# One modulation pair in each of the first six RG-LRU steps, and the last two pairs summed inside the output projection

### Which function is being tuned?

```python
silu_c = jax.nn.silu(c)
mod = (silu_c @ w_mod[l] + b_mod[l])[:, None, :]          # 1024 -> 6 * 1024
sh1, sc1, ga1, sh2, sc2, ga2 = jnp.split(mod, 6, axis=-1)
p_lat = modulate(rmsnorm(x, norm1_g[l]), sh1, sc1) @ w_in[l]
...                                                        # S5 and RG-LRU mixers
x = x + ga1 * (jnp.concatenate([s5_lat, lru_lat], axis=-1) @ w_out[l])
hm = modulate(rmsnorm(x, norm2_g[l]), sh2, sc2)
x = x + ga2 * hier_moe(hm, ...)                            # top-2 of 16 experts
return rmsnorm(x, final_g)
```

### Which lines change?

Each of the steps 0 to 5 weighs one pair, pairs 0 to 5. Pairs 6 and 7 (`ga2`) are loaded after the router's weights, into tiles of their own, and weighed in the output projection: pair 6 after `norm` of tile 0, pair 7 after `norm`, `choose` and `take_late` of tile 1. TensorE sums them into bank 6 after the logits of tiles 0 and 1. VectorE takes the sum from the bank after `choose` of tiles 0 and 1, and the transposes of tiles 1 and 2, which write bank 6 too, wait for that. The bias is added there, from one load of 1024 values. The row goes to DRAM by SyncE, and the load of `ga2` into its tile is issued at the end of the projection's loop.

```diff
--- before.py
+++ after.py
@@ -129,6 +129,9 @@
         gq = at(80, 4, SEQ)
         cosn, sinn = [at(40, 8, NCH), at(96, 8, NCH)], [at(45, 8, NCH), at(101, 8, NCH)]
         zT = at(106, 4, SEQ)
+        wpl = [at(96, KD, 256), at(162, KD, 256)]
+        accl = [at(104 + i, 256) for i in range(2)]
+        biasl, rowl = at(134, 1024, parts=1), at(130, 512, parts=1)
         zq = at(118, CH, P)
         p1, p2 = at(122, 8, NL), at(126, 8, NL)
         toep = at(130, QG, P)
@@ -302,8 +305,8 @@
 
 
         NS = 8
-        PAIRS = 8
-        pairs_of = ((0,), (1, 2), (3,), (4, 5), (6,), (7,), (), ())
+        PAIRS, LATE = 6, 2
+        pairs_of = ((0,), (1,), (2,), (3,), (4,), (5,), (), ())
         r_jobs = [("r", m, n) for m in range(4) for n in range(3)]
         u_jobs = [("u", m, n) for m in range(4) for n in range(3)]
         G = [[("G", s_)] for s_ in range(NS)]
@@ -435,11 +438,9 @@
             load_pair(4)
             load_wg(3)
             load_pair(5)
-            load_pair(6)
             sp.wait_ge(job2, place2[("r", 3, 2)] + 1)
             sp.wait_ge(dm_wu, 16)
             sp.dma_start(w_u3, win[:, :, 384:512]).then_inc(dm_wu, 16)
-            load_pair(7)
             load_bcb(0)
             load_bcb(1)
             sp.wait_ge(dm_uw, 16 * 3)
@@ -468,8 +469,6 @@
             sp.wait_ge(y_ready, NQ)
             sp.wait_ge(dm_row, 16 * PAIRS)
             sp.dma_start(rows, mod_dram[0:3].partition_broadcast(P)).then_inc(dm_rows, 16)
-            for h in range(2):
-                sp.dma_start(ga2h[TT * h:TT * h + TT], mod_dram[3, 512 * h:512 * h + 512].partition_broadcast(TT)).then_inc(dm_ga2, 16)
             wov = t["w_out"].rearrange("(k p) n -> p k n", p=P)
             for i in range(4):
                 k0 = OUT_K[2 * i]
@@ -481,6 +480,13 @@
             w1v = t["w1"].rearrange("e (k p) f -> p e k f", p=P)
             w3v = t["w3"].rearrange("e (k p) f -> p e k f", p=P)
             w2v = t["w2"].rearrange("e (k p) d -> p e k d", p=P)
+
+            def load_late(i):
+                n0 = 2 * D + 512 * (PAIRS + i)
+                for b in range(2):
+                    sp.dma_start(wpl[b], wm[:, :, n0 + 256 * b:n0 + 256 * b + 256]).then_inc(dm_pc, 16)
+            sp.dma_start(biasl, t["b_mod"][2 * D + 512 * PAIRS:2 * D + 512 * PAIRS + 1024].unsqueeze(0)).then_inc(dm_pc, 16)
+            load_late(0)
             sp.dma_start(ew1[0], w1v[:, 0]).then_inc(dm_w[0], 16)
             for j in range(CH):
                 sp.wait_ge(S3["mul_ready"], 2 * j + 2)
@@ -491,6 +497,16 @@
                     sp.dma_start(ew3[0], w3v[:, 0]).then_inc(dm_w[0], 16)
                 sp.wait_ge(S3["h2_ready"], 2 * j + 2)
                 sp.dma_start(h2_dram[P * j:P * j + P], h2[:, j]).then_inc(dm_h2, 16)
+                if j == 0:
+                    sp.wait_ge(acc_ready, PAIRS + 1)
+                    load_late(1)
+                if j in (1, 2):
+                    i = j - 1
+                    sp.wait_ge(mrow_ready, MC + i + 1)
+                    sp.dma_start(mod_dram[3:4, 512 * i:512 * i + 512], rowl).then_inc(dm_row, 16)
+            sp.wait_ge(dm_row, 16 * (PAIRS + LATE))
+            for h in range(2):
+                sp.dma_start(ga2h[TT * h:TT * h + TT], mod_dram[3, 512 * h:512 * h + 512].partition_broadcast(TT)).then_inc(dm_ga2, 16)
 
 
             sp.wait_ge(S3["lg_job"], CH)
@@ -1254,6 +1270,26 @@
             me.did(v.tensor_copy(ebase, ebi))
             did(v.tensor_copy(pcol, pci))
 
+            def weigh_late(i):
+
+                dve.wait_ge(dm_pc, 64 * PAIRS + 16 + 32 * (i + 1))
+                for k in range(KD):
+                    for b in range(2):
+                        if k:
+                            dve.wait_ge(dve3, me.n - 1)
+                            me.did(v.scalar_tensor_tensor(accl[b], wpl[b][:, k], silu_c[:, k, 0:1], accl[b], ALU.mult, ALU.add))
+                        else:
+                            me.did(v.tensor_scalar(accl[b], wpl[b][:, k], silu_c[:, k, 0:1], None, ALU.mult))
+                me.wait()
+                v.nop().then_inc(acc_ready, 1)
+
+            def take_late(i):
+
+                dve.wait_ge(mrow_job, MC + i + 1)
+                if i:
+                    dve.wait_ge(dm_row, 16 * (PAIRS + i))
+                v.tensor_tensor(rowl, banks[6][0:1, :], biasl[:, 512 * i:512 * i + 512], ALU.add).then_inc(mrow_ready, 1)
+
             def first_best(x, top_, hot):
 
                 did(v.tensor_reduce(top_, x, AXX, ALU.max))
@@ -1301,6 +1337,8 @@
                 v.nop().then_inc(S3["slots_ready"], 1)
             for j in range(CH):
                 dve.wait_ge(dm_xt[j % 2], 16 * (j // 2 + 1))
+                if j == 6:
+                    dve.wait_ge(dm_row, 16 * (PAIRS + LATE))
                 for h in range(2):
                     c_ = slice(512 * h, 512 * h + 512)
                     dve.wait_ge(S3["out_job"], 2 * j + h + 1)
@@ -1310,6 +1348,10 @@
                 norm(j)
                 if j:
                     choose(j - 1)
+                if j in (1, 2):
+                    take_late(j - 1)
+                if j in (0, 1):
+                    weigh_late(j)
             choose(CH - 1)
             seat(CH - 2)
             seat(CH - 1)
@@ -1629,9 +1671,17 @@
             pe.wait_ge(S3["s5T_ready"], 8)
             pe.wait_ge(hs_done, NQ)
 
+            def late_sum(i):
+                pe.wait_ge(acc_ready, PAIRS + i + 1)
+                for b in range(2):
+                    mm = nc.tensor.matmul(banks[6][0:1, 256 * b:256 * b + 256], onec, accl[b], start=True, stop=True)
+                mm.then_inc(mrow_job, 1)
+
             def router(j):
                 if j:
                     pe.wait_ge(S3["h2T_ready"], 2 * j)
+                if j in (1, 2):
+                    pe.wait_ge(mrow_ready, MC + j)
                 for b in range(2):
                     pe.wait_ge(S3["h2_ready"], 2 * j + b + 1)
                     for k in range(4):
@@ -1683,6 +1733,8 @@
                     project(j, 1)
                 if j:
                     logit_mm(j - 1)
+                if j in (1, 2):
+                    late_sum(j - 1)
             rank(CH - 2)
             rank(CH - 1)
             pe.wait_ge(S3["mul_ready"], 2 * CH)
```

### Where does the old version spend its time?

The page is one execution under the profiler, slowest core; times in us unless marked ns, Lnnn a source line. Parts: engine busy times, 40 slices in busy tenths (PEclk is TensorE's granted clock), DMA queues, the critical chain, the costliest instruction groups (busy, mean ns, idle before and its releaser), DMA issues.

```text
span 1126.1 us, 19620 instructions
## 1 busy us (share of the span) xinstructions
PE 1004.4 (89%) x7222; PEld 620.2 (55%) x7223; DVE 574.9 (51%) x1358; ACT 345.9 (31%) x492; POOL 246.7 (22%) x277
## 2 busy tenths in 40 slices
PE   3799787899999998999997499999999999999980
PEld 2544333346677675445554266666666666666650
DVE  6758696956998977535646222222222222222224
ACT  5537654563444542123332011111111111111114
POOL 3000000114413111001010333333333232424240
PEclk9999988899999999999998599999999999999995
DMA  9922425424342234722324499996673739999528
GB/s 329 337 83 75 159 87 166 130 62 120 61 94 64 59 90 123 274 94 75 113 75 156 172 380 310 324 336 202 210 242 75 242 69 320 332 370 379 170 47 308
DMA packets 110872, 205.91 MB, mean 183 GB/s; under 512 B 10008, under 2 KB 51624, under 8 KB 110448
## 3 DMA queue, kind: packets, MB, share of 16 engines
q1 hardware_dynamic: 93520, 175.66, 45.0%
q0 software_dynamic: 14736, 28.66, 11.4%
q10 hardware_dynamic: 2576, 1.07, 0.5%
HBM read 171.49 MB, written 27.05 MB: 176 GB/s over the span
## 4 chain that ended last, share of the span: by engine, by line
PE 68%; DVE 20%; DMA 6%; ACT 4%; issue 2%; SPq 0%; POOL 0%; DVEq 0%; POOLq 0%; ACTq 0%
PE bank L1743 13%; PE bank L1716 12%; PE bank L1725 12%; PE bank L1660 6%; PE bank L1509 4%; DVE arena L1116 4%; DMA arena<-b_mod 3%; PE bank L1531 3%; PE bank L1615 2%; PE bank L1500 2%; PE bank L1697 2%; PE bank L1546 1%; PE bank L1548 1%; PE bank L1460 1%; DVE arena L1195 1%
## 5 line engine op out<-in xcount | busy, mean ns | idle before, releaser
L869 ACT ACT_TABLE_LOAD x40 | 51.3, 1283 | 401.3 <-PE bank L1716 401.3
L1716 PE MATMUL bank<-arena 128*64 128x256 f32 x1280 | 146.5, 382 | 1.3 <-DVE arena L1343 1.3
L1725 PE MATMUL bank<-arena 128*64 128x128 f32 x2560 | 146.5, 273 | 0.0
L1743 PE MATMUL bank<-arena 128*64 128x512 f32 x640 | 146.2, 598 | 0.0
L1725 PEld LDWEIGHTS bank<-arena 128*64 128x64 f32 x2560 | 142.5, 137 | 5.8
L1375 DVE TENSOR_TENSOR arena<-arena,bank 128x128 f32<-128x128 f32 x80 | 23.0, 287 | 239.1 <-ACT arena L869 186.4
L1716 PEld LDWEIGHTS bank<-arena 128*64 128x64 f32 x1280 | 92.7, 138 | 65.2 <-issue 23.6
L1660 PE MATMUL bank<-arena 128*128 128x512 f32 x256 | 113.3, 596 | 1.5 <-DVE arena L1230 1.5
L619 POOL DMA_INDIRECT arena<-normed_tokens,arena x42 | 43.1, 1026 | 270.2 <-DVE arena L1352 254.2
L1743 PEld LDWEIGHTS bank<-arena 128*64 128x64 f32 x640 | 42.4, 136 | 75.2 <-issue 75.2
L1660 PEld LDWEIGHTS bank<-arena 128*128 128x128 f32 x256 | 47.6, 190 | 56.9 <-issue 54.0
(11 more groups left out here) (296 smaller groups left out, 1450.2 us busy)
## 6 DMA issues: line engine op xcount, KB each, us to landing
arena<-w SPq DMA_DIRECT2D x48, 2048.0 KB, 18.1
arena<-w_mod SPq DMA_DIRECT2D x24, 1024.0 KB, 10.1
arena<-arena SPq DMA_DIRECT2D x16, 288.0 KB, 3.8
arena<-x SPq DMA_DIRECT2D x2, 2048.0 KB, 10.2
arena<-w_out SPq DMA_DIRECT2D x4, 1024.0 KB, 14.6
arena<-x SPq DMA_DIRECT2D x8, 512.0 KB, 4.4
block_output<-arena SPq DMA_DIRECT2D x8, 512.0 KB, 2.9
normed_tokens<-arena SPq DMA_DIRECT2D x8, 512.0 KB, 2.6
```

What stands on the lines that cost most here:

```text
L869: A(sl, banks[0][:, 0:2 * HC], ACT.Silu).then_inc(S4["sl_ready"], 1)
L1716: mm = nc.tensor.matmul(banks[0][TT * g:TT * g + TT, 0:2 * HC], x_block(k), ew1[s_][:, k, 2 * HC * g:2 * HC * g + 2 * HC], start=(k == 0), ...
L1725: mm = nc.tensor.matmul(banks[1 + c][TT * g:TT * g + TT, 0:HC], x_block(k), ew3[s_][:, k, f0:f0 + HC], start=(k == 0), stop=(k == KD - 1))
L1743: mm = nc.tensor.matmul(banks[5][TT * h:TT * h + TT, :], hT[:, c, TT * g:TT * g + TT], ew2[s_][:, 2 * g + c, 512 * h:512 * h + 512], start ...
```

### What were the times without the change?

| | us |
|---|---|
| time, median of 3 (lowest to highest) | 1130.48 (1128.36 to 1130.53) |
| the profiled execution: its own time | 1127.65 |
| its span in the trace | 1126.1 |
| TensorE busy over the span | 1004.4 (89%) |
| VectorE busy over the span | 574.9 (51%) |
| TensorE busy in 107 to 158 us, granted clock | 44.45 of 51, 0.93 |
| TensorE busy in 158 to 209 us, granted clock | 39.24 of 51, 0.83 |
| TensorE busy in 494 to 615 us, granted clock | 115.88 of 121, 0.97 |
| one pair's sum on TensorE (4 matmuls, line 1515) | 1.02 |
| one pair's weighing on VectorE (16 instructions, line 1116) | 6.42 |

### What was predicted before the run?

The prediction took the RG-LRU steps to be bound by VectorE and the pair loads, with TensorE idle in between, and the output projection by TensorE. 1130.5 - 28.4 + 6 gave 1108 us, range 1101 to 1114.

### Did it help?

The edit saved 2.4% of the run time.

| | before | after |
|---|---|---|
| time, median (lowest to highest), us | 1129.65 (1128.36 to 1130.53) | 1103.28 (1100.85 to 1104.19) |
| the profiled execution: its own time | 1127.65 | 1104.19 |
| its span in the trace | 1126.1 | 1102.6 |

The ratio is 0.9764, with a 95% interval of 0.9744 to 0.9784: the change takes 26.4 us off.

A forecast was written before the change was run, and what follows sets the result against it.

The forecast's parts named there:

- Two steps, one with two pairs and the one behind it: RG-LRU steps: each two steps fall from 50.89 to 36.69 us, 14.2 less; two such doubles give 28.4 us.
- a step of 16.86 us without weighing at its end: RG-LRU steps: length of a step without the second pair, taken between lines 1142 of steps 5 and 6.
- one of 19.83 whose load has landed: RG-LRU steps: step 2 with its pair landed in time, 26.69 us less the wait of 6.86.
- The price in the projection: Output projection: two sums and two stalls put into TensorE's order cost about 6 us.
- The two sums: Output projection, TensorE: summing the two late pairs costs 1.02 us each by the table.
- The two stalls: Output projection, tiles 1 and 2: waiting until VectorE takes each late sum costs about 2 us each.
- The second stall: Output projection, tile 2: pair 7's weighing and the taking exceed VectorE's idle 5.22 us, so about 2 us later again.
- The sum: Whole kernel: 1130.5 less 28.4 in the RG-LRU steps plus 6 in the projection gives 1108 us.
- The other side: RG-LRU steps: ScalarE and TensorE's exchange at reduced clock sets the pace; nothing gained, 6 us remain, 1136 us; slower 0.03.

### Why was the prediction right, and where a term was off?

**The main cause.** Steps 1 and 3 of the RG-LRU weighed two pairs. The second pair's load could be issued only when the first was weighed, and the load of the pair behind it only when the second was. Each was waited for: 2.37 us ahead of the second pair and 6.86 ahead of the next, beside 6.42 of weighing. VectorE's timeline of the kernel before, from step 1 (line 1142) to the second pair's weighing (line 1116):

```profile
108.66 1.49 DVE L1142 SCALAR_TENSOR_TENSOR arena<-arena 128x1283 f32<-128x1283 f32 x1
...
124.87 6.42 DVE L1116 SCALAR_TENSOR_TENSOR arena<-arena,small 128x256 f32<-128x256 f32 x16 [2.37 <-DMA arena<-b_mod]
```

With one pair in each step the stretch from step 1 to step 5 went from 101.78 to 73.02 us: 28.76 less, more than the 26.4 us that the medians show, since the output projection takes 3.5 back. Taken apart on the chip, in the kernel before: with the loads of the second pairs and of the pairs behind them left out and the arithmetic kept, the stretch was 18.80 us shorter; with the loads kept and an eighth of the second pairs' arithmetic, 11.15 shorter. And with the same two pairs moved out but two pairs left in steps 1 and 3, the kernel took 1125.45 us and not 1103.28, and the stretch was 8.3 us shorter and not 28.8.

**Two steps, one with two pairs and the one behind it, from 50.89 to 36.69 us.** The forecast took a step of 16.86 us without weighing at its end and one of 19.83 whose load has landed. This held. They took 35.94 and 37.08, together 73.02 against 73.38 forecast. The parts: a step without a second pair takes 16.17 and 17.32 us (16.86 forecast), and one whose pair has landed 19.77 and 19.76 (19.83 forecast); all six loads landed in time. At the end of the first is where the other engines begin to hold VectorE, which waits 0.93 and 2.08 us for ScalarE there. This is why the change gets less than its parts: the loads and the arithmetic taken out one by one give 29.95 us, the 1.76 us of weighing that were left in make it 31.7, and less the 3.0 us of new waits that is 28.7, against the 28.76 of the change.

**Steps 5 and 6, behind the last step with two pairs.** The forecast put these at nothing, and step 5 to step 7 fell from 33.69 to 31.38 us. Before, TensorE had idled 4.79 us inside the gates of step 6, and the 16 gate instructions behind that took 5.40 us; after, it idled 0.84, and the same 16 took 3.10. TensorE's timelines, before and after:

```profile
217.41 5.40 PE L1460 MATMUL bank<-arena 64*64 64x259 f32 x16 [4.79 <-ACT arena L739]
```

```profile
192.02 3.10 PE L1502 MATMUL bank<-arena 64*64 64x259 f32 x16 [0.84 <-ACT arena L755]
```

Both start 6.97 us behind line 1142 or 1158 of step 5. The granted clock was 0.51 in 217.4 to 222.8 us before and 1.00 in 192.0 to 195.1 after. ScalarE, which takes each gate as it comes, waited less between them, VectorE's wait of 1.62 us for it is gone, and the gates of the next step begin 21.66 us behind the same line and not 23.97, which is the 2.31. That part is the clock's: the same 16 instructions begin at the same point and take 2.30 us less. In the kernel before with four of its loads left out, where these gates took 3.09 us, the stretch was 31.38 us too. The Trainium skill says in "TensorE: Matmul & The Clock Gate", Part 1, that TensorE's clock has two levels, 1.2 and 2.4 GHz, set by how busy it has lately been; the trace agrees, with 0.51 after 4.79 us of idle time and 1.00 after 0.84. But with TensorE filled with spare matmuls in the kernel before, at a clock of 1.00, the stretch from step 1 to step 5 was still 99.04 us. In that stretch the clock is a side effect of the change, and not the cause of its gain.

**The price in the projection.** This term was mis-sized: about 6 us were forecast, 3.53 measured. With the late pairs left out of the changed kernel it took 1099.83 us, 3.5 less, and its projection was as long as before. The two sums cost what was forecast, 1.04 us each in the distance between TensorE's projections. The two stalls, in which TensorE waits until VectorE has taken a sum from the bank, were put at 2 us each; the distances grew by 0.58 and 0.87. The step that failed was to hold the wait for the taking against TensorE's old times: the transposes of tile 1 would have come at 509.04 and had to wait for about 511. But the sum that stands ahead of them in TensorE's order had already moved TensorE by 1.04 us: they waited 0.92 us and not 2. And an old wait of 0.28 us behind the transposes went into the new one. The second stall went the same way, 1.21 us of waiting in place of an old 0.29. The stall overlaps the very work that causes it, and both were counted in full.

**The sum.** Forecast 28.4 less 6, that is 22.4 us and 1108 us; measured 28.8 and 2.3 less 3.5 and 0.7 in the rest, that is 26.9 in the traces and 26.4 in the medians, 1103.28 us. The time lies inside 1101 to 1114, in the lower part. Both misses, the projection's price and the steps that the forecast left out, went the same way, so nothing cancelled; 0.9 us more come from the kernel before, whose median is 1129.65 and not the 1130.5 that the sum starts from.

**The other side.** That ScalarE and TensorE would hold the steps, so that VectorE's freed time turned into waits and the time came to 1136 us, did not come true: of the time freed, 3.0 us became waits for ScalarE. But there is little left to gain there, as after the change TensorE is busy for 110.38 of 112 us in 85 to 197. Busy times in that stretch after the change (length, PE, PEld, DVE, ACT, POOL, granted clock, DMA share, GB/s):

```profile
85.00:197.00 112.00, 110.38 (x377) 46.51 (x374) 101.08 (x140) 83.57 (x103) 3.36 (x7) 1.00 0.36 114
```

And three neighbouring pieces of the chain that ended last (start, us; line 1542 is the input projection, 1557 a pair's sum). It runs through TensorE's jobs there, and not through the weighing:

```profile
123.71 3.65 PE bank L1542 x16
127.36 0.95 PE bank L1557 x4
128.31 7.06 PE bank L1542 x16
```

### What carries over to other kernels?

When a load can be issued only once its buffer has been consumed, spread the consumers evenly: a second one in the same step shows its own load and the next one's too, 18.8 us here, for two such steps, beside 11.2 of arithmetic. Work moved to another stage is cheap if it fits the idle time of the engine that does it; price its waits from the shifted order, since what is inserted ahead of a wait uses part of it up. And when a run changes what is routed, count the blocks before its time is read: two more blocks, at 11.34 us each by the chain, hid a gain of some 19 us here.

### What did the runs show of the hardware?

A load of 2 MB can end in a long, thin tail. The DMA view of the kernel before in 130 to 142 us (moved bytes in forty slices, then its instruction queue):

```profile
GB/s 0 0 0 0 0 0 0 0 157 174 171 287 317 355 358 369 372 348 362 379 389 386 382 365 358 345 348 338 266 82 41 24 24 24 24 14 7 0 0 0
...
q8 instruction: 1, 0.02, 1.1%
```

The same view of the kernel before with 24 spare matmuls, in 134 to 146 us:

```profile
GB/s 0 0 0 0 0 0 0 0 92 191 184 232 355 369 389 393 382 382 382 376 345 358 345 352 352 338 362 348 307 147 24 0 0 0 0 7 0 0 0 0
```

Both run at some 340 to 390 GB/s for most of the load. The first ends in four slices of 24 GB/s, 1.2 us, the second in one, and the weighing behind it waits 6.86 and 5.24 us. The Trainium skill gives 341 GB/s for a transfer of 1 MB, in "DMA: Bandwidth & Descriptors", section Bandwidth, measured there on one that GpSimd issued; the steady part of these loads, which SyncE issues, lies at that and up to 393. In the first run a packet of the instruction queue moved between 131.4 and 133 us, just as the load was issued, and in the second it had moved by 132, ahead of the load issued at 135.5. The other profiles point the same way. Where a packet of instruction queue q8 moved 1 to 2.5 us after the load was issued, in five loads that a weighing waited for, the weighing began 9.72 to 9.83 us after the issue; in nine such loads without a packet of that queue it began after 8.21 to 8.39 us, and in three where the packet came 4 us or more behind the issue after 8.58 to 9.39. One load took 9.27 us with no packet on record, so this is not the only cause. That the packet sets one of the 16 engines back is a guess, as no run here moves it by itself.
